# Hybrid decoder trunk: block 0's first expert queries taken from the transposed residual, block 1's GLA work placed later, and a table of ring slots

**Profile.** One profiled execution on the slowest core, in us unless ns is written; L12 is line 12 of the kernel. 1 busy time (PEld: TensorE's weight loads), 2 busy tenths in 40 slices (PEclk: granted clock), 3 DMA queues, 4 the chain that ended last, 5 costly groups with the idle time before them and its releaser, 6 DMA issues.

```text
span 1590.9 us, 15053 instructions
## 1 busy us (share of the span) xinstructions
PE 1389.8 (87%) x4442; PEld 554.6 (35%) x4442; DVE 1011.0 (64%) x2676; ACT 653.4 (41%) x1866; POOL 590.8 (37%) x538
## 2 busy tenths in 40 slices
PE   7999988899985999998997999999989788697776
PEld 6655424244431223332241424225324234141211
DVE  1229676778884777743456857565666877777744
ACT  1517343544443335332254433334335455444433
POOL 1002444445442334343334333334334435444431
PEclk9999999999998999999999999999999999999999
DMA  7417999999999999999999999999999999999997
GB/s 311 161 60 278 422 420 416 421 421 418 421 408 422 407 422 399 422 418 422 421 399 422 378 422 421 422 421 421 421 421 380 421 420 400 421 421 421 421 421 290
DMA packets 89298, 622.66 MB, mean 391 GB/s; under 512 B 9840, under 2 KB 12544, under 8 KB 14208
## 3 DMA queue, kind: packets, MB, share of 16 engines
q0 software_dynamic: 73728, 536.90, 81.7%
q1 hardware_dynamic: 15312, 84.52, 13.1%
q10 hardware_dynamic: 176, 0.28, 0.1%
HBM read 620.61 MB, written 1.05 MB: 391 GB/s over the span
## 4 chain that ended last, share of the span: by engine, by line
PE 40%; DMA 37%; DVE 12%; ACT 5%; issue 4%; POOL 1%; SPq 0%; POOLq 0%; DVEq 0%; ACTq 0%
DMA ring<-in_peer_uv,experts 37%; PE acc L1706 21%; DVE ring L1342 6%; PE work L1466 6%; PE work L1449 4%; PE work L1438 3%; PE acc L1480 1%; ACT diag L961 1%; PE acc L1668 1%; ACT gelus L959 1%; ACT gelus L958 1%; POOL ring L751 1%; PE work L1420 1%; PE work L1394 1%; DMA weights<-in_ab_w_in 1%
## 5 line engine op out<-in xcount | busy, mean ns | idle before, releaser
L1706 PE MATMUL acc<-ring,diag 128*64 128x512 f32 x2048 | 884.5, 616 | 177.6 <-ACT diag L961 176.5
L751 POOL DMA_INDIRECT ring<-in_peer_uv,experts x512 | 580.0, 1133 | 906.2 <-PE acc L1706 764.8
L1342 DVE CUSTOM_DVE_ANT_0 ring<-ring,hs 128x1024 f32<-128x1024 f32 x512 | 624.8, 1226 | 437.2 <-DMA ring<-in_peer_uv,experts 428.5
L1706 PEld LDWEIGHTS acc<-ring,diag 128*64 128x64 f32 x2048 | 227.9, 138 | 747.0 <-ACT diag L961 401.9
L958 ACT ACTIVATE gelus<-dots 128x1 f32<-128x1 f32 x512 | 103.2, 202 | 716.4 <-DVE dots L1342 715.7
L961 ACT ACTIVATE diag<-pair_ident,gelus 128x64 f32<-128x64 f32 x512 | 178.0, 348 | 16.7
L959 ACT ACTIVATE gelus<-gelus,gates 128x1 f32<-128x1 f32 x512 | 150.8, 295 | 16.6
L1466 PEld LDWEIGHTS work<-hT,weights 128*128 128x128 f32 x480 | 58.0, 196 | 32.6 <-issue 32.5
L1466 PE MATMUL work<-hT,weights 128*128 128x128 f32 x480 | 64.6, 287 | 4.9 <-issue 4.9
L1449 PE MATMUL work<-weights,hT 128*128 128x512 f32 x128 | 64.1, 624 | 0.0
L958 ACT ACT_TABLE_LOAD x40 | 51.3, 1283 | 0.7
(11 more groups left out here) (270 smaller groups left out, 1027.6 us busy)
## 6 DMA issues: line engine op xcount, KB each, us to landing
weights<-in_c_w_in SPq DMA_DIRECT2D x12, 1024.0 KB, 16.7
ring<-in_peer_uv,experts POOLq DMA_INDIRECT x512, 12.3
weights<-in_peer_w_q SPq DMA_DIRECT2D x8, 1024.0 KB, 9.3
weights<-in_ab_w_in SPq DMA_DIRECT2D x6, 1024.0 KB, 8.0
mixT<-in_c_w_in SPq DMA_DIRECT2D x6, 1024.0 KB, 9.5
more<-in_c_w_in SPq DMA_DIRECT2D x6, 1024.0 KB, 9.5
weights<-in_ab_w_out SPq DMA_DIRECT2D x4, 1024.0 KB, 8.1
more<-in_peer_w_q SPq DMA_DIRECT2D x3, 1024.0 KB, 9.4
```

Of the source, the lines that this page charges most:

```text
L751: pool.indirect_dma_start(ring[:, t % SLOTS, :], None, uv_rows, bass.IndirectOffsetOnAxis(ap=experts[:, b, step:step + 1], axis=0))\
L1342: nc.vector.tensor_tensor_reduce(out=ring[:, k, 0:D], in0=ring[:, k, 0:D], in1=hs[:, b, step % 2, :], scale=1.0, scalar=0.0, op0=ALU.mult, ...
L1706: last = nc.tensor.matmul(acc[2 * b + n][rows, :], diag[:, k, :], ring[:, k, D + n * CH:D + (n + 1) * CH], start=False, stop=True, skip_gr ...
```

**Starting point.**

| | before |
|---|---|
| median of 3 | 1588.66 us (1588.55 to 1590.32) |
| the profiled execution, its own time | 1592.65 us |
| its span | 1590.9 us |
| granted TensorE clock, mean | 0.982 |
| busy: PE, DVE, ACT, POOL | 1389.8, 1011.0, 653.4, 590.8 us |
| DMA moved | 622.66 MB, of which 536.90 MB by the gathers' queue |

**Reference program.**

```python
# SEQ=256, D=1024, SB_HEADS=8 (dim 64), GLA_HEADS=4 (dk 64, dv 128, chunk 64)
# PEER_HEADS=8, PEER_TOPK=16, N_KEYS=128, N_EXPERTS=16384

def layer_ab(h, w_in, w_alpha2, b_alpha2, gla_norm, w_out):
    q_sb, k_sb, v_sb, q_g, k_g, v_g, g_g, a_lr = split(h @ w_in)
    o_sb = stick_breaking(q_sb, k_sb, v_sb)      # sigmoid(z) * product of (1 - sigmoid(z)) of later keys
    log_a = log_sigmoid(a_lr @ w_alpha2 + b_alpha2) / 16
    o_g = gla(q_g, k_g, v_g, log_a)              # per chunk: masked scores @ v + q_in @ state before
    o_g = rmsnorm(o_g) * gla_norm * silu(g_g)
    return concat(o_sb, o_g) @ w_out

def peer(h, w_q, subkeys, u_tab, v_tab):
    q = (h @ w_q).reshape(t, 8, 2, 128)
    scores = einsum('thpd,hpnd->thpn', q, subkeys)
    top_s, top_i = top_k(scores, 16)
    cand = top_s[:, :, 0, :, None] + top_s[:, :, 1, None, :]      # 256 pairs, and their indices
    best_s, idx = top_k(cand, 16);  gate = softmax(best_s)
    act = gelu(einsum('td,tkd->tk', h, u_tab[idx]))               # 128 experts per token
    return einsum('tk,tkd->td', gate * act, v_tab[idx])

for i in range(2):
    x = x + mixer_i(rmsnorm(x, norm_mix[i]))     # layer_ab, then the spatial gate
    x = x + peer(rmsnorm(x, norm_ffn[i]), ...)
return rmsnorm(x, final_norm)
```

**Modification.**

- Block 0's first queries (head 0) no longer come from the normed rows. The residual is transposed as it is, in two halves (XT), multiplied by the norm's gains on the way out (XTAKE), and the token's scale (one over the root mean square) is put on the head's scores (DTAKE). The first half starts after the first half of the output projection is added (OHALF). The normed rows themselves, their copy for odd steps (SPREAD) and the next query tile come after the stick-breaking softmax.
- For this head the two index look-ups of `pick` are one (`pick_both`).
- Keys of the stick-breaking attention are kept once (kT) and not in two zero-padded copies (kz); a score matmul contracts 64 rows, and the batches of heads are ordered by the half that they lie in.
- Block 1's GLA scores (GS 1) and keys of chunks 1 and 2 (KD 1) go into block 0's GLA norm; state 1 (KV 1) behind the first ranks; state 2, the read (GLAREAD 1) and the gate product (GG 1, in two pieces) between gather steps 1 and 9. The later parts of block 1's mixer and of layer 0's queries move up to 5 steps later.
- The ring slot of a step comes from a table: six slots for the first 18 steps, then seven in a new cycle, since slot 5 holds weights of the gate product.

```diff
 def in_batch(i):
     if i < 2:
-        return [(hd, 0, 0) for hd in range(4 * i, 4 * i + 4)]
-    return [(hd, kb, 1) for hd in (2 * i - 4, 2 * i - 3) for kb in range(NBLK)]
+        return [(2 * k + i, 0, 0) for k in range(4)]
+    first = (i - 2) // 2 * 4 + i % 2
+    return [(hd, kb, 1) for hd in (first, first + 2) for kb in range(NBLK)]
+def place_in_batches(hd, b):
+    return 4 * (hd % 2) + hd // 2 if b == 0 else hd // 4 * 4 + hd % 2 * 2 + hd % 4 // 2
 STICK_BANK = (0, 1, 2, 3, 0, 1)
+FFN0_SCALE = 2
+FIRST_SLOTS = (0, 1, 2, 3, 4, 6)
+JOINED = 18
+CYCLE = (5, 0, 1, 2, 3, 4, 6)
+SLOT_OF = [FIRST_SLOTS[t % len(FIRST_SLOTS)] if t < JOINED else CYCLE[(t - JOINED) % SLOTS] for t in range(4 * STEPS)]
+USE_OF = [SLOT_OF[:t + 1].count(SLOT_OF[t]) for t in range(4 * STEPS)]
...
-SECOND = (0, 0, 0, (1,))
+FIRST, SECOND = (0, 0, 0, (0,)), (0, 0, 0, (1,))
 def parts_of_layer0():
-    out = [(1, ("TOPK", *SECOND[:2], 1, 4)), (2, ("GLASTAT", 1)), (3, ("TOPK", *SECOND[:2], 1, 5)), (3, ("GLAMEAN", 1)), (4, ("GLAOUT", 1)),
-           (6, ("GLAT", 1)), (7, ("GLATAKE", 1)), (13, ("PROJV", 1)), (15, ("VMORE", 1, 1)), (17, ("VMORE", 1, 2)),
-           (19, ("VMORE", 1, 3)), (20, ("VTAKE", 1)), (21, ("SOUT", 1)), (22, ("STAKE", 1)), (23, ("SPATIAL",)), (37, ("CAUSAL",))]
-    out += [(step, ("OUT", 1, n, q)) for n, steps in enumerate(((24, 26, 28, 30), (43, 46, 48, 51))) for q, step in enumerate(steps)]
-    out += [(53, ("OADD", 1))] + normed(54, "ffn0", 1)
-    out += [(59, ("TRANSPOSE", (1,), "ffn0")), (60, ("HTAKE", (1,), "ffn0")), (62, ("SPREAD", 1))]
-    return (out + projected(5, 0, 0, 1) + ranked(16, 0, 0, 2, 1.2) + ranked(25, 0, 0, 3, 2)
-            + projected(34, 0, 0, 2) + ranked(45, 0, 0, 4, 1.5) + ranked(57, 0, 0, 5, 2)
-            + projected(62, 0, 0, 3) + ranked(74, 0, 0, 6, 2) + ranked(86, 0, 0, 7, 2)
-            + projected(72, 0, 1, 0, 3) + projected(85, 0, 1, 1, 3) + projected(97, 0, 1, 2, 3) + projected(109, 0, 1, 3, 3)
-            + ranked(98, 0, 1, 0, 2) + ranked(109, 0, 1, 1, 2) + ranked(120, 0, 1, 2))
+    out = [(1, ("KV", 2)), (2, ("GLAREAD", 1)), (6, ("GG", 1)), (9, ("GGMORE", 1)), (10, ("GLASTAT", 1)), (11, ("GLAMEAN", 1)),
+           (12, ("GLAOUT", 1)), (14, ("GLAT", 1)), (15, ("GLATAKE", 1)), (18, ("PROJV", 1)), (20, ("VMORE", 1, 1)), (22, ("VMORE", 1, 2)),
+           (24, ("VMORE", 1, 3)), (25, ("VTAKE", 1)), (26, ("SOUT", 1)), (27, ("STAKE", 1)), (28, ("SPATIAL",)), (41, ("CAUSAL",))]
+    out += [(step, ("OUT", 1, n, q)) for n, steps in enumerate(((29, 31, 33, 35), (48, 51, 53, 56))) for q, step in enumerate(steps)]
+    out += [(58, ("OADD", 1))] + normed(59, "ffn0", 1)
+    out += [(64, ("TRANSPOSE", (1,), "ffn0")), (65, ("HTAKE", (1,), "ffn0")), (67, ("SPREAD", 1))]
+    return (out + ranked(1, *SECOND[:2], 1) + projected(10, 0, 0, 1) + ranked(20, 0, 0, 2, 1) + ranked(28, 0, 0, 3, 2)
+            + projected(39, 0, 0, 2) + ranked(49, 0, 0, 4, 1.5) + ranked(59, 0, 0, 5, 2)
+            + projected(65, 0, 0, 3) + ranked(76, 0, 0, 6, 2) + ranked(88, 0, 0, 7, 2)
+            + projected(76, 0, 1, 0, 3) + projected(88, 0, 1, 1, 3) + projected(99, 0, 1, 2, 3) + projected(111, 0, 1, 3, 3)
+            + ranked(100, 0, 1, 0, 1.5) + ranked(110, 0, 1, 1, 2) + ranked(121, 0, 1, 2, 1))
...
-           ("GG", 0), ("KD",), ("GS",), ("GV", 0), ("QKEYS", 0), ("WOUT",), ("SOUT", 0), ("STAKE", 0), ("KV", 0),
+           ("GG", 0), ("KD", 0), ("GS", 0), ("GV", 0), ("QKEYS", 0), ("WOUT",), ("SOUT", 0), ("STAKE", 0), ("KV", 0),
            ("OUT", 0, 0, 0), ("OUT", 0, 0, 1), ("GLAREAD", 0), ("OUT", 0, 1, 0), ("OUT", 0, 1, 1),
-           ("GLASTAT", 0), ("GLAMEAN", 0), ("GLAOUT", 0), ("GLAT", 0), ("GLATAKE", 0), ("OUT", 0, 0, 2), ("OUT", 0, 0, 3), ("OUT", 0, 1, 2), ("OUT", 0, 1, 3),
-           ("VEC", "ffn0", 0), ("STICKZ", 2), ("STICKZ", 3), ("OADD", 0), *normed_now("ffn0", 0),
-           ("TRANSPOSE", (0,), "ffn0"), ("HTAKE", (0,), "ffn0")]
-        + scored(0, 0, 0, (0,)) + [("DTAKE", 0, 0, 0, (0,)), ("SPREAD", 0), ("STICKZ", 4), ("STICKZ", 5), ("QPROD", *SECOND), ("QMORE", *SECOND, 1),
-                                   ("SOFT", 2, 3, 4, 5)]
+           ("GLASTAT", 0), ("GLAMEAN", 0), ("GS", 1), ("GLAOUT", 0), ("GLAT", 0), ("KD", 1), ("GLATAKE", 0), ("OUT", 0, 0, 2), ("OUT", 0, 0, 3),
+           ("OHALF", 0), ("OUT", 0, 1, 2), ("XT", 0), ("OUT", 0, 1, 3), ("XTAKE", 0), ("OADD", 0), ("QPROD", *FIRST), ("XT", 1), ("STICKZ", 2),
+           ("XTAKE", 1), ("NORM", "ffn0", (0,)), ("NMEAN", "ffn0", 0), ("NRECIP",), ("QMORE", *FIRST, 1), ("STICKZ", 3),
+           ("QTAKE", *FIRST), ("QDOT", *FIRST), ("DTAKE", *FIRST), ("STICKZ", 4), ("STICKZ", 5), ("SOFT", 2, 3, 4, 5)]
         + ranked_now(0, 0, 0)
-        + [("QTAKE", *SECOND), ("SOFTLN", 2, 3, 4, 5), ("GV", 1), ("QDOT", *SECOND), ("DTAKE", *SECOND), ("LOG", 2, 3, 4, 5)] + ranked_now(0, 0, 1)[:4]
-        + [("GG", 1), ("GEXP", 0, 0, 1), ("STICKE", 2), ("STICKE", 3), ("KV", 1), ("STICKE", 4), ("STICKE", 5), ("GLAREAD", 1)]
+        + [("KV", 1), ("SOFTLN", 2, 3, 4, 5), ("GV", 1), ("LOG", 2, 3, 4, 5), ("VEC", "ffn0", 0), ("NSCALE", "ffn0", 0), ("SPREAD", 0),
+           ("QPROD", *SECOND), ("QMORE", *SECOND, 1), ("QTAKE", *SECOND), ("STICKE", 2), ("STICKE", 3), ("STICKE", 4), ("STICKE", 5),
+           ("QDOT", *SECOND), ("DTAKE", *SECOND)]
...
-        gg_chunk = ([h[:, 1, k * CH:(k + 1) * CH] for k in range(2)] + [more_rows[:, k * D + CH:(k + 1) * D] for k in (2, 3)]
-                    + [slots(11)[:, k * CH:(k + 1) * CH] for k in range(2)]
+        gg_chunk = ([h[:, 1, k * CH:(k + 1) * CH] for k in range(2)] + [slots(10, 2)[:, k * CH:(k + 1) * CH] for k in range(4)]
                     + [mixT[:, k:k + 4, P:T] for k in (0, 4)])
-        kz = slots(8, 2).rearrange("p (j t) -> p j t", t=T)
-        qT = slots(10).rearrange("p (j t) -> p j t", t=T)
+        kT = slots(8).rearrange("p (j t) -> p j t", t=T)
+        qT = slots(9).rearrange("p (j t) -> p j t", t=T)
...
                         pool.wait_ge(experts_ready, 1 + IDS_ORDER[layer, b, step // TOPK])
-                        if t == 2:
+                        if t == 1:
+                            n = BANKS["KV", 1]
+                            pool.wait_ge(full[n % WB], n // WB + 1)
+                        elif t == 2:
                             n = BANKS["GV", 1]
                             pool.wait_ge(full[n % WB], n // WB + 1)
                         elif t == 4:
                             pool.wait_ge(scores_full, BATCHES)
                         elif t == 5:
+                            pool.wait_ge(sums_full, BATCHES)
+                        elif t == JOINED:
                             n = BANKS["GG", 1]
                             pool.wait_ge(full[n % WB], n // WB + 1)
-                        elif t == 6:
-                            pool.wait_ge(sums_full, BATCHES)
-                        if t >= SLOTS:
-                            pool.wait_ge(rows_used, t - SLOTS + 1)
+                        if USE_OF[t] > 1:
+                            pool.wait_ge(rows_used, t - len(FIRST_SLOTS) + 1 if t < JOINED else t - SLOTS + 1)
                         pool.indirect_dma_start(
-                            ring[:, t % SLOTS, :], None, uv_rows,
+                            ring[:, SLOT_OF[t], :], None, uv_rows,
                             bass.IndirectOffsetOnAxis(ap=experts[:, b, step:step + 1], axis=0))\
-                            .then_inc(row_in[t % SLOTS], 16)
+                            .then_inc(row_in[SLOT_OF[t]], 16)
...
-                    act.wait_ge(masks, N_MASKS)
-                    w = halves(await_bank(act, bank + 3))
-                    for j in range(2):
-                        for r in range(2):
-                            rows = slice(64 * r, 64 * r + 64)
-                            last = nc.scalar.activation(kz[rows, 4 + 2 * j + r, :], w[rows, j, :], ACT.Copy)
-                    last.then_inc(free[(bank + 3) % WB], 1)
+                    nc.scalar.activation(kT[:, 2:4, :], halves(await_bank(act, bank + 3)), ACT.Copy)\
+                        .then_inc(free[(bank + 3) % WB], 1)
...
                     width = len(heads) * 2 * NK
                     w = await_bank(act, bank)
-                    nc.scalar.activation(score_rows(layer, b, m * PHEADS + heads[0], len(heads)), w[:, 0:width], ACT.Copy).then_inc(free[bank % WB], 1)
+                    rows = score_rows(layer, b, m * PHEADS + heads[0], len(heads))
+                    if (layer, b) == (0, 0):
+                        act.wait_ge(scale_kept, 1)
+                        if tuple(args) == SECOND:
+                            act.wait_ge(experts_ready, 1 + IDS_ORDER[0, 0, 0])
+                        nc.scalar.activation(rows, w[:, 0:width], ACT.Copy, scale=scale[:, FFN0_SCALE:FFN0_SCALE + 1])\
+                            .then_inc(free[bank % WB], 1)
+                    else:
+                        nc.scalar.activation(rows, w[:, 0:width], ACT.Copy).then_inc(free[bank % WB], 1)
...
```

(198 more changed lines are left out.)

45 lines of the change are left out of this document (25 added, 20 removed).

**After the run.** New time over old: 1.0139, so slower.

The changed kernel took 1612.42 us in the median (1608.2 to 1613.39, 4 runs) beside 1589.46 us before (1588.55 to 1590.32): slower, ratio 1.0139 with a 95% interval of 1.0119 to 1.016. The profiled execution after took 1608.2 us with a span of 1606.5 us, the shortest of the four, so its trace shows 15.6 us of the loss. DMA traffic is the same 622.66 MB, and the engines' busy times hardly move (PE 1389.1 us, DVE 1011.8 us): nothing was added, something waits. Of the eleven executions of the kernel with both repairs, told further down, one took 1812.9 us at a mean granted clock of 0.651, where every other execution in this document had 0.97 or more, and its ratio leaves that one out.

What follows compares the result with a forecast made beforehand. TensorE and a chain through all engines were taken to bound the kernel before the first gather, DMA after it. Savings of 1.9 + 1.3 + 3.4 + 0.6 = 7.2 us, less 1.7 us, gave 1583.2 us, between 1579.5 and 1588.5 us.

Steps and rivals of the forecast that it cites:

- The two regimes: Before the first gather TensorE and a chain through all engines set the time; after it full DMA engines, share 1.01.
- The first gather 7.2 us earlier: Start of the gathers: 1.9 + 1.3 + 3.4 + 0.6 us saved ahead, moving it from 131.16 to about 124 us.
- From the end of the output projection to head 0's scores the path: Last residual add to scores: 11.3 us becomes about 8 us, 3.4 us less, as half the queries overlap the projection's end.
- the joined look-up: Index look-up before the first gather: six operations of about 0.42 us become three longer ones, 0.6 us less.
- The work taken from in front of the output projection: TensorE loses half the GLA scores and one state sum, some 1.9 us, plus key copies and transposes, 1.3 us.
- The ring stays fed, at a price of 1.7 us of DMA gaps: Early gather steps: six slots for 18 steps, head 1's ranking and 7.5 us of gate product give back 1.7 us.
- The strongest way to the other side: First 60 gather steps: TensorE, not DMA, paces them, giving about 1592 us; no chance of its own stated.
- A net gain of 5.5 us: Whole kernel: 7.2 us of earlier first gather less 1.7 us of DMA gaps, for 1583.2 us.

**Why the prediction was wrong.**

A gain of 5.5 us was forecast, and the kernel took 1612.42 us beside 1589.46 us, 23.0 us more. The main cause is two waits that the moved stages of block 1 put ahead of work of the gathers, one in SyncE and one in VectorE; with both taken out the time is that of the kernel before.

**The two regimes: borne out for time lost, not for time won.** It was said that the DMA engines are full behind the first gather, so that the end moves with the gathers as long as the ring stays fed. For lost time the trace agrees: the DMA engines idled 20.4 us between 140 and 220 us, where before they had a share of 1.01 to 1.02, and with what was won elsewhere this gives the 15.6 us by which the profiled span grew. That an earlier first gather moves the end forward was seen in no run.

**The first gather 7.2 us earlier: right in size, with one part off in the profiled run.** The first gather came at 125.98 us for 131.16 us, 5.2 us earlier; in the profile of the kernel with both waits taken out it came at 123.8 us, 7.4 us earlier. From the end of the output projection to head 0's scores the path fell from 11.3 to 7.5 us (3.4 us were forecast, 3.8 us measured), and the joined look-up gave its 0.6 us (10.35 us from scores to first gather, then 9.76 us). The work taken from in front of the output projection was forecast at 3.2 us and gave 0.8 us in this execution, since the first 128 records of the input projection took 30.08 us for 27.88 us. One later execution had this too (29.81 us) and two with the same early stages did not (27.88 us each), so it does not come from the change; in those two the output projection ended 3.0 us earlier than before.

**The ring stays fed, at a price of 1.7 us of DMA gaps: this is the step that failed.** The 1.7 us were taken without a working; what was named for them was a shorter ring, a ranking, and 7.5 us of gate product on a TensorE that is busy 20.00 of 20.00 us, that is, how much work an engine has. Nothing was put down for the moved state and read of the GLA, nor for the transfers that stand behind a wait in SyncE's program. The loss came from the order in which the engines wait, and it was 20.4 us of idle DMA. Two edits show it:

- SyncE had two small loads of block 1's value weights that wait for the gate product, and behind them, with no need to wait for it, the 2 MB of the second query weights. The move of the gate product into steps 6 to 9 held all three: the query weights left at 178.66 us for 149.10 us, one gather step ahead of their use, TensorE stood for 9.0 us, and GpSimd, which waits for used rows, had no slot to fill for 13.84 us. With the two small loads issued behind the weights the kernel took 1602.51 us, 9.9 us less. The kernel before, with nothing changed but a wait that holds this load for 11.6 us, took 1602.36 us beside 1591.53 us (ratio 1.0082, 1.0063 to 1.0101).
- The last state of the GLA, moved to step 1, made VectorE wait 7.3 us for a matmul that stood on TensorE behind two gather steps, and held the ranking and the dot products behind it. With the state and the read put back ahead of the gather the kernel took 1604.15 us, 8.3 us less. The read also held the query weights, which overwrite what it reads: they left at 162.53 us with only the small loads out of the way, and at 139.21 us with the read back as well.

With both edits it took 1592.45 us beside 1591.53 us for the kernel before (ratio 1.0003, 0.9992 to 1.0014). These two waits are the main cause, and the measured loss is gone with them. While VectorE waited for the state, the next head's scores lay ready from 141.46 us and were taken up only at 149.14 us, behind it. The Trainium skill, "Perfetto Trace Analysis", section "Per-instruction lifecycle", says of these engines that "ACT/DVE/GPSIMD are strict FIFO"; this trace agrees.

**The strongest way to the other side: right direction, wrong cause.** It was said that TensorE would pace the first 60 gather steps and that the 7.5 us of gate product and the shorter ring would bring the time to 1592 us, 20 us less than what was measured. TensorE was less busy after, not more: 9.53 of 20 us from 180 to 200 us. The kernel with both edits kept that gate product and that ring and lost nothing, and the kernel before with nothing changed but its ring, six slots for the first 18 steps, gave a ratio of 1.0009 (0.9999 to 1.0018).

**A net gain of 5.5 us: wrong even without the two waits.** With both waits taken out the kernel starts its gathers 7.4 us ahead and ends level. Only part of that lead was DMA work: between 120 and 140 us the DMA share was 0.72 for 0.48, which is 4.8 us, since the sixth row had to wait for its slot and was asked for only 3.7 us earlier. The lead is spent between 160 and 200 us, with 4.4 us of idle DMA, while ScalarE waits 4.92 us for the second half of the gate product with the next rows' gelus behind it. How much the gate product's new place costs by itself was not measured, so the cause of this last part stays open.

**What to carry to other kernels.**

When a stage is moved, list for every engine, and for the one that issues the transfers too, what stands behind its waits in program order: a load that needs nothing from the moved stage may be held by a load that does. Moved work is priced by who waits behind it, not by its busy time or by the slack of the engine. A transfer whose consumer is a fixed step away should leave well ahead of it, ahead of any load that waits for something else. An earlier start of the main stream is not yet a gain: here 7.4 us brought nothing measurable, since the lead was spent in the stages that follow the start.

**What the runs showed of the hardware.**

- TensorE's clock fell in the wait, so that the work behind it was slower too. Windows of the kernel after, 5 us each (us, busy PE, PEld, DVE, ACT, POOL, PEclk, which is the granted clock, DMA share, GB/s):

```profile
180.00:185.00 5.00, 3.53 (x4) 0.74 (x4) 3.10 (x8) 4.32 (x17) 0.00 (x0) 0.53 0.98 382
185.00:190.00 5.00, 0.14 (x1) 0.00 (x0) 4.56 (x10) 3.96 (x12) 0.94 (x1) 0.50 1.05 422
195.00:200.00 5.00, 5.00 (x26) 3.51 (x26) 0.00 (x0) 0.00 (x0) 0.00 (x0) 0.77 0.00 0
```

  Between the end of the gate product at 177.7 us and 194.1 us TensorE ran four gather records. The granted clock was 0.53 and 0.50, the lower of the two levels (1.2 GHz), and it was back at 1.00 (2.4 GHz) only from 200 us on. The 16 query records that came first after the wait took 3.54 us, the next 16 took 1.98 us, so the lower clock cost those 16 some 1.6 us. The Trainium skill, "TensorE: Matmul & The Clock Gate", section "What's actually happening", says that the array goes to 1.2 GHz after idling and to 2.4 GHz after sustained work; this trace agrees.
- A wait for a transfer can hide behind "issue": the 9.0 us for the query weights had no DMA's name in the list of PE's waits, and only the chain of waits and SyncE's timeline gave it.
- A gap in the gathers cost nothing while another large transfer filled it: with six slots in the kernel before a row was asked for 7.2 us later, the DMA share from 140 to 160 us stayed at 1.00, and the time at a ratio of 1.0009 (0.9999 to 1.0018).
- The same load of 2 MB landed in 11.1 and 14.8 us (its two halves, from issue) where gathers were in flight, and in 5.1 and 7.1 us where it was issued at 162.53 us, into a gap of the gathers.
